# Two value-cache blocks loaded ahead of the attention, and three orders changed at its end

## The edit

- Value blocks 0 and 1 of each layer no longer pass through the ring. They are loaded into the states' buffer as soon as the last four units' stores are done, in the queue between the last w_out block and the first w_k block. The ring holds 18 blocks in the attention, not 20. In layer 1 the first state loads also wait until value block 1 has been used.
- The copy of the sample result out of PSUM stands ahead of the first two splits of w_o on ScalarE; one of these splits now stands between the copy and the turned result, two behind it. VectorE's order follows.
- The store of the memory values waits until the attention's output has been split, and stands behind the load of the experts' constants.

```diff
--- before.py
+++ after.py
@@ -123,7 +123,8 @@
         return out
 
 
-ATTEND = "kkwk" + "kkwk" + "kkwv" + "vvwv" + "vvvv"
+EARLY = 2
+ATTEND = "kkwk" + "kkwk" + "kkwv" + "wvvv" + "vv"
 HALVES = 2
 LAYER_PLACES = [IN_BLOCKS + KT + 2 * 4 + len(ATTEND) + 4 + HALVES * EXPERT_BLOCKS, 0]
 ATTEND_AT = [sum(LAYER_PLACES[0:l]) + IN_BLOCKS + KT + 2 * 4 for l in range(DEPTH)]
@@ -205,7 +206,7 @@
         piece_done = sem("piece_done")
         state_in = [sem(f"state_in{s}") for s in range(STATE_SLOTS)]
         state_out = [sem(f"state_out{s}") for s in range(STATE_SLOTS)]
-        mem_in = sem("mem_in")
+        mem_in, early_in = sem("mem_in"), sem("early_in")
         act_step, dve_step, pool_step = sem("act_step"), sem("dve_step"), sem("pool_step")
         gate_sum, gates_in, lin_free = sem("gate_sum"), sem("gates_in"), [sem("lin_free0"), sem("lin_free1")]
         sq_ready, ss_ready, rs_ready, h_full, h_high, h_ready, x_ready = (sem(n) for n in (
@@ -469,6 +470,7 @@
                             if l:
                                 sp.wait_ge(state_out[u], 16 * (state_count(l, u) - 1))
                                 sp.wait_ge(dec_mv, l * UNITS)
+                                sp.wait_ge(cs_v, (l - 1) * NB + EARLY)
                             load_state(l, u)
                 for j in range(SLOTS):
                     load(t["w_out"][l, j])
@@ -489,10 +491,15 @@
                 sp.dma_start(t["o_pst"][l, :, NH + SP:UNITS, :], tiles3(proj, V_R, RH, 0, P)).then_inc(pst_out[2], 16)
                 for j in range(SLOTS, KT):
                     load(t["w_out"][l, j])
+                sp.wait_ge(dec_mv, (l + 1) * UNITS)
+                for u in range(UNITS - STATE_SLOTS, UNITS):
+                    sp.wait_ge(state_out[u % STATE_SLOTS], 16 * state_count(l, u))
+                for b in range(EARLY):
+                    sp.dma_start(stream[:, b * BLOCK:(b + 1) * BLOCK], t["vc"][l, b]).then_inc(early_in, 16)
                 for name in ("w_k", "w_q"):
                     for j in range(4):
                         load(t[name][l, j])
-                nth = {"k": 0, "v": 0, "w": 0}
+                nth = {"k": 0, "v": EARLY, "w": 0}
                 for kind in ATTEND:
                     b = nth[kind]
                     if kind == "k":
@@ -915,9 +922,13 @@
 
                 def value_cache(b):
 
-                    s, before = r.block()
-                    pe.wait_ge(landed[s], 16 * before + 16)
-                    vc = slot(s)
+                    if b < EARLY:
+                        pe.wait_ge(early_in, 16 * EARLY * (l + 1))
+                        vc = stream[:, b * BLOCK:(b + 1) * BLOCK]
+                    else:
+                        s, before = r.block()
+                        pe.wait_ge(landed[s], 16 * before + 16)
+                        vc = slot(s)
                     for mt in range(2):
                         for h in range(CAH):
                             p0 = ((mt * CAH + h) * NB + b) * HROWS
@@ -1486,17 +1497,17 @@
                 ca_out(CAH - 1)
                 for h in range(CAH):
                     out_high(h)
-                for _ in range(2):
-                    split_high(act, r)
                 act.wait_ge(cs_v, (l + 1) * NB)
                 act.activation(csO, bank(5, 0, 2 * P), ACT.Copy).then_inc(cs_o, 1)
+                split_high(act, r)
                 act.wait_ge(cs_turn, l + 1)
                 for d in range(2):
                     act.activation(tiles3(proj, CA_O, KT, SEQ, NB).rearrange("p (h d) t -> p d h t", d=2)[:, d],
                                    bank(7, d * P, P).rearrange("p (h t) -> p h t", h=CAH)[:, :, 0:NB], ACT.Copy).then_inc(cs_oc, 1)
                 act.wait_ge(cs_oc, 2 * (l + 1))
                 act.activation(tiles3(projR, CA_OH, KT, SEQ, NB), tiles3(proj, CA_O, KT, SEQ, NB), ACT.Copy).then_inc(o_high, 1)
-                split_high(act, r)
+                for _ in range(2):
+                    split_high(act, r)
 
                 def added_square(j):
 
@@ -2008,12 +2019,12 @@
                     dve.wait_ge(o_high, OH0 + h + 1)
                     os = tiles3(proj, CA_O + 2 * h, 2, 0, SEQ)
                     dve.tensor_tensor(tiles3(projR, CA_O + 2 * h, 2, 0, SEQ), os, f32(tiles3(projR, CA_OH + 2 * h, 2, 0, SEQ)), ALU.subtract).then_inc(o_low, 1)
-                for _ in range(2):
-                    split_low(dve, r)
+                split_low(dve, r)
                 dve.wait_ge(o_high, OH0 + CAH + 1)
                 dve.tensor_tensor(tiles3(projR, CA_O, KT, SEQ, NB), tiles3(proj, CA_O, KT, SEQ, NB),
                                   f32(tiles3(projR, CA_OH, KT, SEQ, NB)), ALU.subtract).then_inc(o_low, 1)
-                split_low(dve, r)
+                for _ in range(2):
+                    split_low(dve, r)
                 for j in range(KT):
                     add_to_x(L0 + lin_of["o"] + j, Q0 + piece_of["o"] + j, j, 1)
                 norm(l * NORMS + 3, lambda j: pcol(l, G_FFN + j), None if l % 2 else 3 * l + 2)
@@ -2283,9 +2294,10 @@
                 ins.then_inc(cs_q, 1)
                 pool.dma_start(t["o_mk"][l], tiles3(proj, CA_K, KT, 0, MEM)).then_inc(dma_out, 16)
                 pool.wait_ge(v_turn, CAH * (l + 1))
-                pool.dma_start(t["o_mv"][l], tiles3(proj, CA_VT, KT, 0, MEM)).then_inc(dma_out, 16)
                 if l % 2 == 1:
                     pool.dma_start(mc, t["moec"]).then_inc(moe_const, 16)
+                pool.wait_ge(o_low, (CAH + 1) * (l + 1))
+                pool.dma_start(t["o_mv"][l], tiles3(proj, CA_VT, KT, 0, MEM)).then_inc(dma_out, 16)
                 pool.wait_ge(dma_out, 16 * OUTS * (l + 1))
                 if l % 2 == 0:
                     continue
```

## The computation

```python
def memory_kv(mem, g, w_k, w_v):
    mn = rmsnorm(mem, g)
    k = jnp.einsum('bmd,de->bme', mn, w_k).reshape(b, MEM_LEN, CA_HEADS, CA_DH)
    v = jnp.einsum('bmd,de->bme', mn, w_v).reshape(b, MEM_LEN, CA_HEADS, CA_DH)

def cross_attn(h, mem_k, mem_v, w_q, w_o):
    s = jnp.einsum('bqhd,bmhd->bhqm', q, mem_k).astype(jnp.float32) * (CA_DH ** -0.5)
    p = jax.nn.softmax(s, axis=-1)
    o = jnp.einsum('bhqm,bmhd->bqhd', p, mem_v).reshape(b, length, D_MODEL)
    return jnp.einsum('bld,de->ble', o, w_o)
...
x = x + token_mixers(rmsnorm(x))                                # W_in, the mixers with their states, W_out
x = x + cross_attn(rmsnorm(x), mem_k, mem_v, w_ca_q, w_ca_o)    # 4 heads, 256 memory tokens
x = x + ffn(rmsnorm(x))                                         # dense in layer 0, 8 experts in layer 1
```

## Baseline

| | |
|---|---|
| time, median of 3 runs (range) | 1936.74 us (1935.51 to 1941.62) |
| profiled execution: its time, its span | 1942.17 us, 1940.2 us |
| busy: TensorE, VectorE, ScalarE | 95%, 67%, 55% |
| chain that ended last: TensorE, VectorE, DMA, ScalarE | 67%, 16%, 11%, 4% |
| 1 MB loads, median us from issue to landing: w_k, w_q, w_out | 5.0, 4.9, 4.9 |
| the same for vc (values), w_v, w_o | 7.7, 8.6, 11.0 |
| 1 MB stores of the memory keys, the memory values | 5.7, 12.6 |
| DMA in 492 to 512 us (output projection, layer 0) | share 0.66, 242 GB/s |

### One profiled run, no edit

The page is one execution under the profiler, slowest core; times in us unless marked ns, Lnnn a source line. Parts: engine busy times, 40 slices in busy tenths (PEclk is TensorE's granted clock), DMA queues, the critical chain, the costliest instruction groups (busy, mean ns, idle before and its releaser), DMA issues.

```text
span 1940.2 us, 30934 instructions
## 1 busy us (share of the span) xinstructions
PE 1834.7 (95%) x12364; PEld 1666.4 (86%) x12364; DVE 1291.1 (67%) x1829; ACT 1058.5 (55%) x1706; POOL 357.9 (18%) x334
## 2 busy tenths in 40 slices
PE   7999989999899999999999998799999999999997
PEld 6999989997799988999899986688888888877886
DVE  5754876443556567655855623579869878887986
ACT  4445455443445454455445433267757766766775
POOL 4960232000000008922330000040003003000000
PEclk9999979999899999999979998799999999999999
DMA  7554345458546463553445468159968978996994
GB/s 291 174 173 158 122 137 199 152 192 317 202 160 205 154 227 125 180 177 121 161 128 183 149 257 334 66 205 366 365 234 313 373 261 297 353 343 222 351 355 167
DMA packets 73602, 434.06 MB, mean 224 GB/s; under 512 B 8372, under 2 KB 13044, under 8 KB 33012
## 3 DMA queue, kind: packets, MB, share of 16 engines
q1 hardware_dynamic: 71332, 425.19, 60.7%
q0 software_dynamic: 2128, 6.91, 1.0%
HBM read 407.58 MB, written 24.48 MB: 223 GB/s over the span
## 4 chain that ended last, share of the span: by engine, by line
PE 67%; DVE 16%; DMA 11%; ACT 4%; issue 1%; SPq 0%; DVEq 0%; ACTq 0%
PE ps L561 13%; PE ps L562 13%; PE ps L563 13%; PE ps L1114 8%; DVE wL L300 8%; PE ps L1140 4%; DMA ring<-x_down_dram 4%; DMA ring<-x_gu_dram 4%; ACT wH L294 2%; DMA ring<-w_v_dram 2%; PE ps L1097 2%; DVE stream L1858 2%; PE ps L541 1%; PE ps L801 1%; PE ps L1152 1%
## 5 line engine op out<-in xcount | busy, mean ns | idle before, releaser
L300 DVE TENSOR_TENSOR wL<-ring,wH 128x1024 fp32r<-128x1024 f32 (+1 forms) x704 | 834.4, 1214 | 400.6 <-ACT wH L294 395.3
L294 ACT ACTIVATE wH<-ring 128x1024 fp32r<-128x1024 f32 (+1 forms) x704 | 707.7, 1026 | 288.7 <-PE ps L563 117.2
L561 PE MATMUL ps<-hH,wH 128*128 128x264 f32 x1376 | 401.4, 292 | 15.5 <-DVE hL L1641 8.1
L562 PE MATMUL ps<-hL,wH 128*128 128x264 f32 x1376 | 393.1, 286 | 0.0
L563 PE MATMUL ps<-hH,wL 128*128 128x264 f32 x1376 | 392.5, 285 | 0.0
L1114 PE MATMUL ps<-wH,projR 128*128 128x512 f32 (+1 forms) x1152 | 293.6, 376 | 0.0
L561 PEld LDWEIGHTS ps<-hH,wH 128*128 128x128 f32 x1376 | 262.1, 190 | 24.2 <-issue 20.3
L562 PEld LDWEIGHTS ps<-hL,wH 128*128 128x128 f32 x1376 | 262.3, 191 | 0.6
L563 PEld LDWEIGHTS ps<-hH,wL 128*128 128x128 f32 x1376 | 261.2, 190 | 0.0
L561 PE MATMUL ps<-projR,wH 128*128 128x264 f32 (+1 forms) x816 | 239.7, 294 | 10.3 <-DVE projR L1976 5.9
L1114 PEld LDWEIGHTS ps<-wH,projR 128*128 128x128 f32 x1152 | 211.0, 188 | 35.3 <-ACT wH L294 0.6
(11 more groups left out here) (357 smaller groups left out, 2426.1 us busy)
## 6 DMA issues: line engine op xcount, KB each, us to landing
ring<-x_gu_dram SPq DMA_DIRECT2D x96, 1024.0 KB, 7.0
ring<-x_down_dram SPq DMA_DIRECT2D x60, 1024.0 KB, 7.3
ring<-w_in_dram SPq DMA_DIRECT2D x56, 1024.0 KB, 5.0
ring<-x_gu_dram SPq DMA_DIRECT2D x48, 768.0 KB, 5.7
ring<-w_gu_dram SPq DMA_DIRECT2D x22, 1024.0 KB, 5.0
stream<-states_dram SPq DMA_DIRECT2D x32, 512.0 KB, 4.2
ring<-w_out_dram SPq DMA_DIRECT2D x16, 1024.0 KB, 4.9
o_states_dram<-stream SPq DMA_DIRECT2D x32, 512.0 KB, 4.2
```

Of the source, the lines that this page charges most:

```text
L294: act.activation(wH[:, buf * PIECE:buf * PIECE + n], slot(s, half * n, n), ACT.Copy).then_inc(hi_ready, 1)
L300: dve.tensor_tensor(wL[:, buf * PIECE:buf * PIECE + n], slot(s, half * n, n), f32(wH[:, buf * PIECE:buf * PIECE + n]), ALU.subtract).then_ ...
L561: pe.matmul(dst, wh, high(k0 + k), start=k0 + k == 0, stop=False)
L562: pe.matmul(dst, wh, low(k0 + k), start=False, stop=False)
```

## Expected

The prediction took the attention's end to be bound by transfers and the stage before by TensorE. From 1936.7 us, 5.5 us a layer plus perhaps less slow start made 11 to 13 us over two layers: 1924.5 us, range 1918 to 1932.

## On the chip

The kernel needs nearly the same time, 0.49% less.

| | before | after |
|---|---|---|
| time, median (range), 16 executions each | 1936.68 us (1928.96 to 1946.67) | 1926.33 us (1922.37 to 1938.24) |
| ratio, 95% interval | | 0.9951 (0.9936 to 0.9967) |
| profiled execution, span | 1940.2 us | 1936.5 us |

A forecast was written before the change was run, and what follows sets the result against it.

The forecast's parts named there:

- w_o is asked for only when value block 4 has been used: End of cross-attention: of 9.3 us removed from the backlog not all is won, since w_o's ask waits for value block 4.
- w_o lands at 483.5 us at best: Layer 0, w_o's load: an unhindered 1 MB takes about 5 us, landing near 483.5; the projection starts near 486.5, not 492.02.
- The reordered copy alone gives about 1.5 us a layer: ScalarE before the output projection: the reordered copy alone gives about 1.5 us, the second split and its wait.
- 5.5 us a layer in all: Start of the output projection: near 486.5 us instead of 492.02, 5.5 us sooner, the reordered copy included.
- The end of the attention is bound by transfers: Attention's end: 7 MB at 338 GB/s take 22 us from 466.69; removing two value blocks and the store takes off 9.3 us.
- Less idle may spare part of the projection's slow start: Output projection: less idle before it may spare part of its slow start, 0.59 us for the first matmul.
- The loads ahead of w_k and the store behind the attention stop nobody: 2 MB in the thinly used stage and the store behind the projection's start should not stop TensorE; otherwise 1946 us.

## Looking back

### Why the prediction came out right, and where its reasoning missed

Names used here: w_o is the first block of the output projection's weights; its flight is the time from its ask to its landing. The stretch runs from the ask for the third w_v block, inside the attention, to the first matmul of the output projection: 63.56 us in layer 0 and 63.09 in layer 1 before, 58.03 and 58.18 after.

The forecast was 1924.5 us (1918 to 1932) and 11 to 13 us less; the medians are 1926.33 us and 10.35 us less. **The main cause of the gain is that w_o, asked for at the same point of the attention as before, lands 4.0 us sooner in layer 0 and 3.6 in layer 1 (10.73 and 10.51 us in flight before, 6.77 and 6.87 after), because two value blocks (3 and 4, which now land earlier) and the 1 MB store no longer take up the transfers just ahead of it and beside it.** With the early load of the two blocks alone w_o took 8.45 and 7.95 us, with the moved store alone 7.72 and 8.64. The new order of copy and splits adds 1.4 us a layer. Together the stretch is 5.53 and 4.91 us shorter.

- *w_o is asked for only when value block 4 has been used, so not all can be won.* Right: that moment did not move (48.87 us into the stretch before, 48.73 after). 3 MB less were priced at 9.3 us and gave 4, and an unhindered load of about 5 us leaves no more than 5.7 to win in a flight of 10.73.
- *w_o lands at 483.5 us at best, 6.2 us after its ask, and the projection starts 3.0 us later.* Measured 6.77 and 6.87 us, then 2.53 and 2.52. The sum of 9.2 us came close (9.30 and 9.39) because one part was too short and the other too long, which is luck. The load of about 5 us that the forecast names gives 482.3, not 483.5; it has no term for the rest. What the flight still shares is the last value block: asked for 2.0 us before w_o (479.66 and 481.68 us), it takes 4.9 us.
- *The reordered copy alone gives about 1.5 us a layer, though TensorE waits 4.9 us for this copy.* Right in size: with the order alone, w_o still flew 10.75 us in layer 0, the time from its landing to the projection fell from 3.96 to 2.53 us, and the stretch by 1.3 and 0.9 us; the time stayed at a ratio of 0.9999 (0.9966 to 1.0032).
- *5.5 us a layer in all.* Measured 5.53 and 4.91.
- *The end of the attention is bound by transfers: from 466.69 us on five value blocks, the store and w_o, 7 MB, move at 338 GB/s until w_o lands; two of the blocks leave this backlog and move in a thinly used stage.* This step failed in its mechanism, though its sum came out. 338 GB/s is a mean over the whole attention end, over a dry spell (share 0.01 in 462 to 466 us) and a burst at 395 to 423 GB/s. In the part of the stretch up to w_o's ask TensorE waited only 0.4 us, and that part did not get shorter, so transfers bind only what follows. From 466.69 us to w_o's landing at 488.06 they moved 376 GB/s, 8.0 million bytes and not the 7.3 million of seven blocks, as part of the next w_o blocks, asked for from 480.25 us on, went with them; rate and volume were both too low, and the two misses cancelled. And the stage into which the two blocks' load was moved is not what won the time: with both asked for inside the attention, 34 us ahead of w_o's ask, all else as in the change, w_o flew 6.88 and 6.91 us and the time ratio was the same 0.9951 (0.9919 to 0.9982). What the two blocks do is give up two places in the ring, so that value blocks 3 and 4 are asked for some 13 us sooner and land before the burst.
- *Less idle may spare part of the projection's slow start.* It did not. In layer 1 the granted clock was 0.50, the lower of its two levels (1.2 GHz), from the first matmul at 1204.64 us to 1210.7, with the matmuls 0.22 us apart, and 0.99, the upper level (2.4 GHz), with 0.12 us from then on; before, it was 0.50 from 1203.76 to 1208.5 us (two windows of after, then one of before: length; PE, PEld, DVE, ACT, POOL busy; granted clock, DMA share, GB/s):

```profile
1204.64:1210.70 6.06, 6.06 (x27) 6.06 (x28) 3.86 (x4) 2.31 (x3) 0.86 (x1) 0.50 0.99 396
1210.70:1214.00 3.30, 3.30 (x29) 3.30 (x28) 1.72 (x3) 1.47 (x3) 0.00 (x0) 0.99 1.02 420
...
1203.76:1208.50 4.74, 4.74 (x21) 4.74 (x22) 2.36 (x2) 1.90 (x2) 0.00 (x0) 0.50 1.01 422
```

The Trainium skill, page "TensorE: Matmul & The Clock Gate", Part 1, says that "the default state is throttled, and activity releases the throttle"; this trace agrees. From its first matmul to its last addition the projection took 27.13 and 27.87 us before, 27.10 and 28.51 after. The forecast time, 12.2 us less, held 1.2 us for this beyond two times 5.5; that term and layer 1's 0.6 us are what is missing in the 10.4 us of the two stretches.
- *The loads ahead of w_k and the store behind the attention stop nobody.* Right: from the first matmul of the mixers' output projection to that of the key projection 48.82 us passed before (324.72 to 373.54) and 48.82 after (327.70 to 376.52), and the 27.10 us above hold the moved store in layer 0.

Each part matters: with the load alone the stretch was 2.4 and 2.7 us shorter, with the store alone 2.6 and 1.3, with the order alone 1.3 and 0.9. With the store put back into the whole change 1.2 and 1.6 us of the gain were lost, with the two blocks put back into the ring 1.4 and 1.3. Each of these stretches was read in one execution.

Left open: asking for w_o sooner than at the use of value block 4 was not tried; that ask now stands at the start of the chain that ends the stretch.

### What to carry to other kernels

A mean DMA share of 0.88 can hide a dry spell and a burst: cut it into windows of a few microseconds and set the asks of the issuing engine beside them, before pricing bytes at the mean rate. In a ring, taking a block out is worth the earlier ask of the blocks behind it, and when the block itself is loaded can be unimportant (here 338.19 us or 447.55, the same gain). Before counting on the longest wait of an engine, follow the chain to what lands last: the wait on the copy was 4.9 us and its cure alone 1.3, since the load stood right behind it.

### What the runs showed of the hardware that was not expected

The granted clock of TensorE differs between executions of one kernel, and the time with it, by more than the parts of the change are worth. Of 31 executions of the kernel before, the slowest (1949.59 us) had a mean granted clock of 0.955, the fastest (1925.86 us) 0.967; of the 16 of the kernel after, the slowest (1938.24 us, the profiled one) had 0.957, the fastest (1922.37 us) 0.967. In the profiled executions it differs in stages on which the change does not act. In 200 to 300 us it was 0.88 before, 0.88 with the early load alone and 0.83 after, though nothing of the change acts before that time. In layer 1's mixers:

```profile
900.00:1000.00 100.00, 95.72 (x651) 89.69 (x650) 70.07 (x173) 45.53 (x155) 30.60 (x19) 0.81 0.39 126
```

is the kernel after, and

```profile
900.00:1000.00 100.00, 93.28 (x716) 88.03 (x715) 75.10 (x189) 48.57 (x164) 33.05 (x21) 0.91 0.43 136
```

the one with the moved store alone. From the last addition of layer 0's attention (518.08 and 517.90 us) to the ask for the third w_v block of layer 1 (1146.46 and 1133.96) they took 628.4 and 616.1 us, 12.3 us apart. The early load of layer 1, which only the first of the two has in this stage, does not explain that: the whole change with the store put back, which has it too, took 616.3 us (513.82 to 1130.16). That is why parts worth 2 to 10 us are told apart here by a stretch within each trace.
